# Expert routing by ranks, two expert pairs ahead of the loop, residual products moved forward

### Which function is being tuned?

```python
x = layer_norm(DEEPNORM_ALPHA * x + (1.0 + gt1) * y, ln1_g, ln1_b)
h = layer_norm(x) * (1.0 + sc2) + sh2
g_prob = softmax(h @ w_rg + b_rg)
g_p, g_idx = top_k(g_prob, 1)                      # one group per token
e_in = (logits of the 4 experts of that group)     # h @ w_re + b_re
top_l, top_i = top_k(e_in, 2)                      # two experts per token
w_k = softmax(top_l) * g_p
for e in range(16):
    out += gates[:, e:e+1] * ((silu(h @ w_gate[e]) * (h @ w_up[e])) @ w_down[e])
x = layer_norm(DEEPNORM_ALPHA * x + (1.0 + gt2) * out, ln2_g, ln2_b)
```

### Which lines change?

The group and the two experts come from ranks: each value is compared with all four of its set, ties count only earlier places, and the number of those that beat it is its rank. Tests on the ranks give `picked`. The values for the gates are computed after `pick`. Both residual products are issued earlier, the row of slot numbers has a product of its own ahead of the router, and the counts of loads go to another bank. The first two pairs are written out ahead of the loop, the number of rounds is read behind them, and a pair's first product waits for the two halves of the gathered tokens one at a time.

```diff
             mod_strips(6)
-            mod_strips(7)
-            strips_sum(6)
-            strips_sum(7)
...
             residual(0)
+            mod_strips(7)
+            strips_sum(6)
+            strips_sum(7)
+            claim(O, "slot_row")
+            upto, ones = tri[:, 0:P], tri[:, P:SEQ]
+            pe.matmul(O.ap[:, 0:SLOT_TOKENS], ones, tri[:, 0:SLOT_TOKENS], start=True, stop=True).then_inc(O.full, 1)
+            residual(1)
...
-            residual(1)
-            for i in MOD_LATE:
-                modulation(i)
+            modulation(MOD_LATE[0])
             pe.wait_ge(picked_ready, 1)
             claim(X, "places")
...
-            pe.matmul(X.ap[:, 16:32], upto, picked[:, 1, :], start=False, stop=True)
-            pe.matmul(X.ap[:, 32:48], ones, picked[:, 0, :], start=True, stop=False)
-            pe.matmul(X.ap[:, 32:48], ones, picked[:, 1, :], start=False, stop=True)
-            pe.matmul(X.ap[:, 48:48 + SLOT_TOKENS], ones, tri[:, 0:SLOT_TOKENS], start=True, stop=True).then_inc(X.full, 1)
+            pe.matmul(X.ap[:, 16:32], upto, picked[:, 1, :], start=False, stop=True).then_inc(X.full, 1)
+            claim(G0, "loads")
+            pe.matmul(G0.ap[:, 0:16], ones, picked[:, 0, :], start=True, stop=False)
+            pe.matmul(G0.ap[:, 0:16], ones, picked[:, 1, :], start=False, stop=True).then_inc(G0.full, 1)
+            modulation(MOD_LATE[1])
...
             gather(0, "taken")
-            pe.wait_ge(rounds_ready, 1)
-            n_pairs = pe.value_load(rounds_i[0:1, 1:2], min_val=PAIRS, max_val=PAIRS * ROUNDS)
...
-            for b in (MO, MX):
-                pe.wait_ge(b.free, b.nth("start", "taken"))
-            last_even = pe.value_load(rounds_i[0:1, 3:4], min_val=PAIRS - 2, max_val=PAIRS * ROUNDS - 2)
...
-                for b in (MO, MX):
-                    pe.wait_ge(b.free, q * 2 + 1)
...
                     for k in range(KD):
+                        if kind == 0 and k % 4 == 0:
+                            y = (MO, MX)[k // 4]
+                            pe.wait_ge(y.free, y.nth("start", "taken") if first else q * 2 + 1)
...
-            with pe.Fori(0, last_even, 2) as q:
+            even_and_odd(0)
+            pe.wait_ge(rounds_ready, 1)
+            last_even = pe.value_load(rounds_i[0:1, 3:4], min_val=PAIRS - 2, max_val=PAIRS * ROUNDS - 2)
+            for b in EXPERT_BANKS:
+                b.again()
+            with pe.Fori(2, last_even, 2) as q:
                 even_and_odd(q)
...
             normed(1)
+            dve.sem_inc(alpha_ready, 1)
...
-            dve.sem_inc(alpha_ready, 1)
+            dve.wait_ge(O.full, O.nth("first", "slot_row"))
+            dve.tensor_copy(slot_row[:, 0, :], O.ap[:, 0:SLOT_TOKENS]).then_inc(O.free, 1)
...
-            first_best(rt[:, :, 0:N_GROUPS], 2, 8)
...
-            first_best(small(9), 10, 13)
-            do(dve.scalar_tensor_tensor(small(14), small(13), -MASKED, small(9), ALU.mult, ALU.add))
-            first_best(small(14), 11, 15)
...
+            for op, over_groups, over_experts in ((ALU.is_gt, group_beats, beats), (ALU.is_equal, group_ties, ties)):
+                v = rt[:, :, 0:N_GROUPS]
+                st.done(dve.tensor_tensor(square(over_groups), each_row(v), each_column(v), op))
+                for tb in range(TB):
+                    v = of_experts(tb)
+                    st.done(dve.tensor_tensor(over_experts[:, tb].rearrange("p g (a b) -> p g a b", b=PER_GROUP), each_row(v), each_column(v), op))
...
+            st.done(dve.tensor_tensor(all_ties, all_ties, across(earlier, TB * N_GROUPS), ALU.mult))
...
+            st.done(dve.tensor_tensor(all_beats, all_beats, all_ties, ALU.add))
...
+            st.done(dve.tensor_reduce(rank[:, :, :].rearrange("p t (g e) -> p (t g) e", g=N_GROUPS), all_beats.rearrange("p n (a b) -> p n a b", b=PER_GROUP), AX_X, ALU.add))
+            st.settle()
+            do(dve.tensor_scalar(group_rank[:, :, :], group_rank[:, :, :], 0.5, None, ALU.is_lt))
...
+            do(dve.scalar_tensor_tensor(grouped(picked[:, :, :]), grouped(rank[:, :, :]), 1.5, chosen, ALU.is_lt, ALU.mult))
+            dve.sem_inc(picked_ready, 1)
...
+            take_modulation(MOD_LATE[0])
             dve.wait_ge(X.full, X.nth("first", "places"))
```

More of the change, by code:

```diff
@@ L404, in two_blocks @@
         alpha_ident = view(at + 5 * D + 192, 1, P)
+        at_beats = at + 5 * D + 384
+        beats, ties = (view(at_beats + i * SEQ // 2, TB, N_GROUPS, PER_GROUP ** 2) for i in range(2))
+        group_beats, group_ties = (view(at_beats + SEQ + i * 32, TB, N_GROUPS * N_GROUPS) for i in range(2))
+        rank, hot_first, hot_second, of_group = (view(at_beats + SEQ + 64 + i * 32, TB, N_EXPERTS) for i in range(4))
+        group_rank, before = view(at_beats + SEQ + 192, TB, N_GROUPS), view(at_beats + SEQ + 208, PER_GROUP, PER_GROUP)
         at += 6 * D
@@ L1072, in _ @@
                 product_rows("first", "route", "route", h_t, route_w, KD, 0, N_GROUPS + N_EXPERTS, last=tb == 1, blocks=(tb,))
-            residual(1)
-            for i in MOD_LATE:
-                modulation(i)
+            modulation(MOD_LATE[0])
             pe.wait_ge(picked_ready, 1)
             claim(X, "places")
-            upto, ones = tri[:, 0:P], tri[:, P:SEQ]
             pe.matmul(X.ap[:, 0:16], upto, picked[:, 0, :], start=True, stop=True)
             pe.matmul(X.ap[:, 16:32], ones, picked[:, 0, :], start=True, stop=False)
-            pe.matmul(X.ap[:, 16:32], upto, picked[:, 1, :], start=False, stop=True)
-            pe.matmul(X.ap[:, 32:48], ones, picked[:, 0, :], start=True, stop=False)
-            pe.matmul(X.ap[:, 32:48], ones, picked[:, 1, :], start=False, stop=True)
-            pe.matmul(X.ap[:, 48:48 + SLOT_TOKENS], ones, tri[:, 0:SLOT_TOKENS], start=True, stop=True).then_inc(X.full, 1)
+            pe.matmul(X.ap[:, 16:32], upto, picked[:, 1, :], start=False, stop=True).then_inc(X.full, 1)
[3 more added lines that the diff above has]
+            modulation(MOD_LATE[1])
             end()
@@ L1131, in weights_of @@
                     return up_w[e]
-                for b in (MO, MX):
-                    pe.wait_ge(b.free, q * 2 + 1)
+                first = isinstance(q, int) and q == 0
                 claim(M0, "gate", q)
@@ L1184, in even_and_odd @@
                             [(odd_up_landed, q * 16 + 32), (expert_landed[3], q * 16 + 32)], odd_up_w, last)
-            with pe.Fori(0, last_even, 2) as q:
+            even_and_odd(0)
[4 more added lines that the diff above has]
+            with pe.Fori(2, last_even, 2) as q:
                 even_and_odd(q)
-            for b in (M0, M1, MO, MX):
+            for b in EXPERT_BANKS:
                 b.again()
@@ L1191, in _ @@
             for y in (MO, MX):
-                pe.wait_ge(y.free, n_pairs * 2 + 1)
-            pe.wait_ge(M1.free, n_pairs * 2 + M1.given)
-            scatter(n_pairs, stop=True)
+                pe.wait_ge(y.free, last_even * 2 + 5)
+            pe.wait_ge(M1.free, last_even * 2 + 4 + M1.given)
+            scatter(last_even + 2, stop=True)
             end()
@@ L2785, in _ @@
                 shifted(tb)
-            dve.sem_inc(alpha_ready, 1)
+            dve.wait_ge(O.full, O.nth("first", "slot_row"))
+            dve.tensor_copy(slot_row[:, 0, :], O.ap[:, 0:SLOT_TOKENS]).then_inc(O.free, 1)
+            st.done(dve.memset(before[:, :, :], 0.0))
+            st.settle()
+            for e in range(1, PER_GROUP):
+                st.done(dve.memset(before[:, e, 0:e], 1.0))
             for b in (MO, MX):
@@ L2831, in _ @@
-            dve.tensor_tensor(small(0), rt[:, :, 0:N_GROUPS], over(one(2), N_GROUPS), ALU.subtract).then_inc(route_in, 1)
[L2832 to L2837, removed]
@@ L2838, in _ @@
-            st.settle()
-            first_best(small(9), 10, 13)
-            do(dve.scalar_tensor_tensor(small(14), small(13), -MASKED, small(9), ALU.mult, ALU.add))
-            first_best(small(14), 11, 15)
[L2842 to L2846, removed]
@@ L2847, in _, with square, of_experts, each_row @@
-            st.settle()
-            dve.sem_inc(picked_ready, 1)
+            def square(v):
+                return v.rearrange("p t (a b) -> p t a b", b=PER_GROUP)
+            def of_experts(tb):
+                return rt[:, tb, N_GROUPS:].rearrange("p (g e) -> p g e", g=N_GROUPS)
+            def each_row(v):
+                return v.unsqueeze(2).broadcast_to([*v.shape[0:2], PER_GROUP, v.shape[2]])
+            def each_column(v):
+                return v.unsqueeze(3).broadcast_to([*v.shape, PER_GROUP])
@@ new lines, in _ @@
+            earlier = before[:, :, :].rearrange("p a b -> p (a b)")
+            all_beats, all_ties = (v.rearrange("p t g n -> p (t g) n") for v in (beats, ties))
+            st.done(dve.tensor_tensor(group_ties[:, :, :], group_ties[:, :, :], across(earlier, TB), ALU.mult))
+            st.done(dve.tensor_tensor(all_ties, all_ties, across(earlier, TB * N_GROUPS), ALU.mult))
+            st.settle()
```

(36 more changed lines are left out.)

### What did one profiled run look like?

One profiled execution on the slowest core, in us unless ns is written; L12 is line 12 of the kernel. 1 busy time (PEld: TensorE's weight loads), 2 busy tenths in 40 slices (PEclk: granted clock), 3 DMA queues, 4 the chain that ended last, 5 costly groups with the idle time before them and its releaser, 6 DMA issues.

```text
span 1677.0 us, 22363 instructions
## 1 busy us (share of the span) xinstructions
PE 1593.2 (95%) x9359; PEld 1237.2 (74%) x9359; DVE 940.1 (56%) x1374; ACT 653.9 (39%) x960; POOL 27.2 (2%) x89
## 2 busy tenths in 40 slices
PE   5999999989999889999999999999999999999998
PEld 1998755454445377687888899978768788889986
DVE  2876766642222365556675656545466567556653
ACT  1543411011111243556545444335265744543441
POOL 1000010100000000000000000000000000000000
PEclk9999999999999989999999999999999999999999
DMA  9455527899999933333345455545424235435651
GB/s 308 176 200 188 204 62 271 330 390 412 406 423 380 371 127 129 117 124 108 146 152 172 132 184 173 197 151 193 154 76 151 101 127 189 162 127 188 201 179 72
DMA packets 153090, 333.33 MB, mean 199 GB/s; under 512 B 17699, under 2 KB 69157, under 8 KB 140709
## 3 DMA queue, kind: packets, MB, share of 16 engines
q1 hardware_dynamic: 147440, 326.94, 53.7%
q10 hardware_dynamic: 5558, 5.06, 0.9%
HBM read 330.94 MB, written 1.05 MB: 198 GB/s over the span
## 4 chain that ended last, share of the span: by engine, by line
PE 82%; DVE 8%; DMA 4%; ACT 4%; issue 1%; ACTq 0%; POOL 0%; POOLq 0%; DVEq 0%; SPq 0%
PE ps_g L737 19%; PE ps_g L718 16%; PE ps_g L1142 6%; PE ps_g L1282 6%; PE ps_s L1538 4%; PE ps_p L1538 3%; PE ps_o L785 3%; PE ps_g L878 3%; PE ps_p L718 2%; DVE ring_r L2296 2%; PE ps_o L1171 2%; PE ps_s L718 1%; DMA ring<-in_w_mod_dram 1%; PE ps_x L1171 1%; PE ps_x L691 1%; DMA arena<-in_w_up_dram 1%
## 5 line engine op out<-in xcount | busy, mean ns | idle before, releaser
L2296 DVE TENSOR_TENSOR ring_r<-ring,late_w 128x4096 fp32r<-128x4096 f32 (+1 forms) x50 | 217.0, 4339 | 153.4 <-ACT late_w L1858 153.4
L1858 ACT ACTIVATE late_w<-ring 128x4096 fp32r<-128x4096 f32 (+1 forms) x50 | 178.1, 3562 | 127.9 <-PE ps_p L1538 42.8
L737 PE MATMUL ps_g<-hf_high,ring_r 128*128 128x256 f32 x640 | 179.0, 280 | 0.0
L737 PE MATMUL ps_g<-hf_high,late_w 128*128 128x256 f32 x576 | 162.1, 281 | 0.0
L737 PE MATMUL ps_g<-h_t_r,late_w 128*128 128x256 f32 x576 | 161.2, 280 | 0.0
L737 PEld LDWEIGHTS ps_g<-hf_high,ring_r 128*128 128x128 f32 x640 | 122.0, 191 | 0.0
L737 PEld LDWEIGHTS ps_g<-h_t_r,late_w 128*128 128x128 f32 x576 | 108.6, 189 | 0.0
L737 PEld LDWEIGHTS ps_g<-hf_high,late_w 128*128 128x128 f32 x576 | 108.1, 188 | 0.0
L1882 ACT ACTIVATE arena<-arena,neg_max 128x256 f32<-128x256 f32 (+1 forms) x160 | 71.5, 449 | 40.6 <-DVE neg_max L2351 40.6
L1142 PE MATMUL ps_g<-arena 128*64 128x512 f32 x288 | 84.0, 592 | 0.0
L718 PE MATMUL ps_g<-early_w,first_low 128*128 128x512 f32 (+1 forms) x176 | 68.7, 390 | 4.1 <-ACT arena L1844 2.1
(11 more groups left out here) (697 smaller groups left out, 3710.1 us busy)
## 6 DMA issues: line engine op xcount, KB each, us to landing
ring<-in_w_in_dram SPq DMA_DIRECT2D x31, 2048.0 KB, 7.7
ring<-in_w_gate_up_dram SPq DMA_DIRECT2D x44, 1024.0 KB, 6.9
arena<-in_w_down_dram SPq DMA_DIRECT2D x16, 2048.0 KB, 14.0
ring<-in_w_mod_dram SPq DMA_DIRECT2D x10, 2048.0 KB, 11.1
ring<-in_w_down_dram SPq DMA_DIRECT2D x10, 2048.0 KB, 7.8
arena<-in_w_up_dram SPq DMA_DIRECT2D x8, 2048.0 KB, 14.6
ring<-in_w_gate_dram SPq DMA_DIRECT2D x8, 2048.0 KB, 14.6
ring<-in_w_up_dram SPq DMA_DIRECT2D x4, 2048.0 KB, 18.3
```

Source lines behind the costliest of these rows:

```text
L737: ins = pe.matmul(b.ap[:, (f % 2) * SEQ:(f % 2 + 1) * SEQ], a[:, k, f * P:(f + 1) * P], x[:, k, :], start=k == 0 and i == 0, stop=k == nk ...
L1858: act.activation(high_of(name, rnd)[:, 0:n], ring[:, slot, 0:n], ACT.Copy).then_inc(high_ready.sem, 1)
L2296: dve.tensor_tensor(ring_r[:, slot, 0:n], ring[:, slot, 0:n], high_of(name, rnd)[:, 0:n].bitcast(F32), ALU.subtract).then_inc(low_ready.se ...
```

### How long did it take before?

| | |
|---|---|
| Time, median of 3 runs | 1679.87 us (1677.07 to 1680.33) |
| Profiled execution | 1678.72 us, span 1677.0 us |
| TensorE (PE) busy | 1593.2 us, 95% |
| Weight loads (PEld) busy | 1237.2 us, 74% |
| VectorE (DVE) busy | 940.1 us, 56% |
| ScalarE (ACT) busy | 653.9 us, 39% |
| Mean granted TensorE clock | 0.989 |
| DMA | 333.33 MB, mean 199 GB/s |
| Chain that ended last | PE 82%, DVE 8%, DMA 4%, ACT 4% |

### What was expected?

The prediction took a TensorE-VectorE chain from modulation to the first expert product as setting the end, with weight loads limiting the gain. Terms 0.8 - 1.8 - 0.5 - 2.2 + 1.3 = -2.4 us gave 1677.4 us, range 1674.2 to 1680.6.

### Faster or slower?

The kernel needs nearly the same time, 0.19% more.

The changed kernel takes 1683.69 us (median of 22 runs, 1681.47 to 1687.65) against 1679.73 us for the kernel before in the same comparison. The ratio is 1.0019, 95% interval 1.0012 to 1.0026: slower by 3.2 us, 2.0 to 4.4; the two medians as they stand differ by 4.0 us, inside that interval. The profiled execution took 1684.8 us, with a span of 1683.1 us.

The account below looks back on a forecast made before the run.

Parts of the forecast that it names:

- The 2.16 us of idle before the first expert product nearly vanish, 2.2 us less: TensorE before the first expert product: gather copies awaited half by half and rounds read later, 2.2 us less.
- Nothing else moves: Rest of the kernel: no time changes beyond the summed terms, which come to -2.4 us.
- Ranks save 1.8 us: Expert choice, 343.86 to 348.27 us: fewer, wider steps than repeated maxima, 2.6 us in place of 4.4.
- The gather waits for less, 0.5 us: Ahead of the gather: the slot row is ready and the loads come later, 0.5 us less.
- The first residual product delays the modulation by 0.8 us: Ahead of the last modulation strips: a 1.98 us product moves where only 1.21 us is idle, 0.8 us more.
- The second residual product did not set the end where it stood: Stretch after the router: the product leaves a place where it did not set the end; no term in the sum.
- The read of the number of rounds into a register costs 1.3 us behind the second pair: Between the second and third expert pair: the later read puts back 1.3 us of the 2.2 saved.
- The weights let most of 2.4 us through: Weight transfers, 421 to 423 GB/s in most slices: holes allow most of 2.4 us, hardly more than 3.5.
- The forecast's own way to a slower kernel: Delayed modulation strips push back loads; low clock hits gather and first expert products: 1683 us, chance 0.12 of over 0.2% slower.

### Why was the prediction wrong?

It forecast 1677.4 us, 2.4 us less, from terms on TensorE and VectorE. The change made the kernel 3.2 us slower (ratio 1.0019, 1.0012 to 1.0026), because it delays ScalarE. The routing ends with an exponential on ScalarE; behind it ScalarE issues eleven small DMAs and then copies the gathered tokens, which the first expert product needs. The change moves the subtraction that feeds the exponential behind the late modulation (values that VectorE takes from further products of TensorE), so the exponential goes from 347.94 to 354.30 us, and the issues (354.31 to 359.28) now fall between the gather and the copies. With the issues alone moved behind the copies, the kernel took 1679.18 us, 0.9988 of the kernel before (0.9975 to 1.0001): 5.2 us better than the change, intervals apart, and level with the kernel before. With the late subtraction alone put into the kernel before, that one became 6.9 us slower (4.4 to 9.4); its profile shows 5.3 us between the gather and the end of the first pair's gate and up products, and 1.8 us ahead of the gather that the moved line does not explain.

In the two profiled executions, from one step of the chain to the next: the router product ends 1.3 us later, the choice gives back 1.9, the stretch from the choice to the gather costs 0.95 more, the gather 0.4, the idle time behind it 1.85, and the first pair's two products 1.5. That is the 4.1 us by which the second pair starts later; the forecast had -2.4.

Term by term:

- *The 2.16 us of idle before the first expert product nearly vanish, 2.2 us less.* This is the step that failed. The idle became 4.01 us, ended by ScalarE's copy. The argument looked at what TensorE waits for (two copies, a register) and not at what stands ahead of the copies in ScalarE's own order. The change was known to compute the values for the gates behind `pick`, and the trace before had the issues right behind the exponential. With the issues out of the way the idle was indeed gone.
- *Nothing else moves.* The longer idle time had a second price: the granted clock was 0.50 from 360 to 362 us and 0.72 over the next two, and the first pair's two products took 15.44 us where 13.95 were enough before, and 13.88 with the issues moved.
- *Ranks save 1.8 us.* Right: 4.41 us became 2.54.
- *The gather waits for less, 0.5 us.* Wrong: from `picked` (the finished choice) to the gather it took 3.16 us before and 4.11 after. With the residual product and one late modulation gone from there TensorE idles 2.03 us for `picked`, the granted clock is 0.50 from 346 to 352 us, the products that count places and loads take 0.43 us each, not 0.22, and the second late modulation, now ahead of the gather, takes 1.91 us.
- *The first residual product delays the modulation by 0.8 us.* It was about 0.5 us. But the row of slot numbers shares a bank with the turned rows (the router's input, transposed), and its copy on VectorE holds TensorE for another 0.67 us (wait at 339.34 us); the router product ends 1.3 us later in all.
- *The second residual product did not set the end where it stood.* Nearly right for the old place: the place products began 0.3 us after `picked`. But its new place is worth more than was seen. Put back behind the router in the changed kernel, it made that one 4.4 us slower, 1.0045 of the kernel before: TensorE idled 2.15 us where the first residual product had stood, and the router product took 6.86 us at half clock where it takes 3.65.
- *The read of the number of rounds into a register costs 1.3 us behind the second pair.* It added no gap: the second pair's last product began at 413.32 us and took 3.43, and the third pair began at 416.75.
- *The weights let most of 2.4 us through.* The rate taken as the limit, 423 GB/s, is passed in single slices (up to 429), and the term is shown up to the fourth pair only: with the issues moved, its up product, which waits for its weight, started at 447.04 us in place of 449.42, 2.4 us earlier. But there it took 8.78 us in place of 7.09, at a granted clock of 0.64 from 447 to 450 us, in the last pair TensorE waited 0.24 us for an up weight, and 0.2 us was left behind the experts.
- *The forecast's own way to a slower kernel: late modulation strips push back the loads, and low clock falls on the gather and the first expert products, 1683 us.* The time fits the measured 1683.7 us, but in part by luck. The low clock did fall there. The strips came only 0.5 us late, though, and up to 360 us the loads ran as before (within 30 GB/s in each slice of 7.75 us). With the issues moved the first expert products ran at full clock while the low clock ahead of the gather stayed (0.50 from 346 to 352 us), and the loss was gone. ScalarE's order, which makes the first products late and so slow, is no part of it.

In the profile the late start was not given back later. It was 4.1 us at the second pair and 3.8 us behind the experts; the stretch up to the wait of the fourth pair for its weight took back 0.35.

The page "TensorE: Matmul & The Clock Gate" of the Trainium skill lists, in the table under its title, ScalarE's queue as strict FIFO; the trace agrees, the copy of a half gathered by about 354 us comes at 359.32, after the last issue. The page "Trainium Kernel Development and Optimization" of the Trainium skill says under Key Constraints that issuing from several engines at once "only saves the sequencer's issue time"; here that time is what hurt, 4.97 us on ScalarE for eleven issues (354.31 to 359.28).

### What carries over to other kernels?

When an operation is moved, follow its result to the engine that waits for it, and read what stands behind that wait in the same engine's order: DMA issues and copies queued there move along with it. Put issues that nothing needs soon behind the copies that the critical engine needs. And a product that looks like filler may be what keeps TensorE's clock up for the small products behind it (3.65 us became 6.86 here), so read the granted clock of the stretch before taking it away.

### What did the runs show of the hardware that was not expected?

- Eleven small DMA issues held ScalarE for 4.4 to 5.5 us, 0.28 to 0.62 us each as a rule and up to 1.09.
- The router's 32 small products (128x20) took 3.65 us at full clock and 6.86 us at 0.50, so even products of 20 columns followed the granted clock.
- After 4.01 us of idle in the changed kernel, and 5.61 us in the kernel before with the late subtraction alone, the first expert products ran at 0.50 for 3 to 4 us, but after the 2.16 us of the kernel before at 1.00. In the fourth pair the clock fell after 2.1 and 2.7 us of wait in the two kernels with the issues moved (to 0.64 over 3 us; 1.7 us lost in each), but not after 2.1 and 2.2 us in the changed kernel and the one before. The length of the idle time alone does not tell it.
